# Dilated attention: the inverse of the softmax sums on VectorE or on ScalarE

### What does this kernel compute?

```python
e = jnp.exp(logits - m)
s = jnp.sum(e, axis=-1)
o = jnp.einsum('bnrhqk,bnkrhe->bnqrhe', e, vb)
o = o / s...
lse = m + jnp.log(s)
...
wts = jax.nn.softmax(jnp.stack(lses, axis=0), axis=0)
o_dil = jnp.sum(wts[..., None] * jnp.stack(outs, axis=0), axis=0)
```

### What was edited?

The two passes over the sums on ScalarE (logarithm, then exponential of its negative) go; VectorE takes the reciprocal of the sums from PSUM into the same buffer, just ahead of the product that reads it.

```diff
-            def inverse(pr, unit):
...
-                nc.scalar.wait_ge(p_unit, k + 1)
-                if k >= 2:
-                    nc.scalar.wait_ge(v_amix, k - 1)
-                act_(out=rs[up, k % 2, :], in_=bank(4 + k % 2)[sp_, :], func=AF.Ln).then_inc(a_rln, 1)
-                nc.scalar.wait_ge(a_rln, k + 1)
-                act_(out=rs[up, k % 2, :], in_=rs[up, k % 2, :], func=AF.Exp, scale=-1.0).then_inc(a_rex, 1)
             for pr in range(4):
                 for j in range(NDB):
                     exponential(pr, j)
-                    if j - 2 in UNIT_END:
-                        inverse(pr, UNIT_END.index(j - 2))
-                    if j == 1 and pr > 0:
-                        inverse(pr - 1, 7)
-            inverse(3, 7)
...
                 up = slice(64 * hh, 64 * hh + 64)
-                nc.vector.wait_ge(a_rex, k + 1)
+                sums = slice(64 * (1 - hh), 64 * (1 - hh) + 64)
+                nc.vector.wait_ge(p_unit, k + 1)
+                if k >= 2:
+                    nc.vector.wait_ge(v_amix, k - 1)
+                v.reciprocal(out=rs[up, k % 2, :], in_=bank(4 + k % 2)[sums, :]).then_inc(v_inv, 1)
+                nc.vector.wait_ge(v_inv, k + 1)
                 v.tensor_tensor(out=mixT[up, 4 + pr, c * 512:(c + 1) * 512].rearrange("p (a b r) -> p a b r", b=4, r=4),
                                 in0=bank(4 + k % 2)[up, :].rearrange("p (r b a) -> p a b r", b=4, r=4),
                                 in1=rs[up, k % 2, :].rearrange("p (r b a) -> p a b r", b=4, r=4), op=ALU.mult).then_inc(v_amix, 1)
```

More of the change, by code:

```diff
@@ L282, in build @@
     a_gln, a_gsg = S("a_gln"), S("a_gsg")
-    a_exp, a_rln, a_rex = S("a_exp"), S("a_rln"), S("a_rex")
+    a_exp = S("a_exp")
     a_ess, a_eln, a_ers, a_hsq, a_fb, a_hc, a_hT, a_sg = (S("a_ess"), S("a_eln"), S("a_ers"), S("a_hsq"), S("a_fb"), S("a_hc"), S("a_hT"),
@@ L291, in build @@
     o_zero = S("o_zero")
-    v_one, v_vst, v_dq, v_dk, v_amix = S("v_one"), S("v_vst"), S("v_dq"), S("v_dk"), S("v_amix")
+    v_one, v_vst, v_dq, v_dk, v_inv, v_amix = S("v_one"), S("v_vst"), S("v_dq"), S("v_dk"), S("v_inv"), S("v_amix")
     v_est, v_h, v_hid, v_sgm, v_ple = S("v_est"), S("v_h"), S("v_hid"), S("v_sgm"), S("v_ple")
```

### What does the profiler show before the change?

How to read it: one execution, slowest core, us unless ns; L and a number is a source line. 1 busy time by engine, 2 the same in 40 slices (tenths; PEclk the granted TensorE clock), 3 DMA queues, 4 the chain that set the end, 5 groups by cost and what they waited for, 6 DMA issues and landing times.

```text
span 2126.0 us, 45741 instructions; the slowest of 8 cores (2099.6 to 2126.0 us)
## 1 busy us (share of the span) xinstructions
PE 1961.5 (92%) x18640; PEld 1235.8 (58%) x18640; DVE 852.0 (40%) x1110; ACT 946.6 (45%) x1518; POOL 122.4 (6%) x105
## 2 busy tenths in 40 slices
PE   4997899988999999899989869999989999999997
PEld 2455355543449954797444554555434699449953
DVE  3566333237341045202775653331553400550055
ACT  6448365558330034204753573565673200441164
POOL 2000000000000100100010000000000010001100
PEclk9999899889999999999999998996899999999999
DMA  9930011540458644964456200115415676469723
GB/s 211 190 53 2 1 46 56 80 159 11 69 70 81 72 72 78 116 65 63 127 125 149 41 2 1 46 56 80 159 23 75 72 72 72 78 80 108 75 70 119
DMA packets 261261, 166.19 MB, mean 78 GB/s; under 512 B 191008, under 2 KB 248512, under 8 KB 260800
## 3 DMA queue, kind: packets, MB, share of 16 engines
q0 software_dynamic: 189872, 93.97, 35.6%
q1 hardware_dynamic: 71184, 69.30, 10.2%
HBM read 234.15 MB, written 23.07 MB: 121 GB/s over the span
## 4 chain that ended last, share of the span: by engine, by line
PE 74%; ACT 8%; issue 8%; DVE 6%; DMA 3%; SPq 1%; ACTq 0%; DVEq 0%; POOLq 0%
PE pp L322 52%; PE pp L530 6%; PE pp L560 5%; PE pp L549 4%; PE pp L584 3%; DMA wbA<-w_mlp_out 2%; ACT junk L930 1%; DVE sgm L1303 1%; PE pp L630 1%; PE pp L591 1%; ACT ogg L842 1%; DVE orr L1180 1%; DVE tmp L1268 1%; ACT orr L851 1%; DVE mixT L1184 1%
## 5 line engine op out<-in xcount | busy, mean ns | idle before, releaser
L1283 DVE SCALAR_TENSOR_TENSOR hidT<-pp,sqr 128x512 bf16<-128x512 f32 x256 | 175.3, 690 | 436.9 <-ACT sqr L966 436.9
L966 ACT ACTIVATE sqr<-pp 128x512 f32<-128x512 f32 x256 | 152.6, 597 | 261.5 <-PE pp L322 233.5
L322 PE MATMUL pp<-wbA,hidT 128*128 128x128 bf16 x4096 | 234.2, 220 | 11.4 <-DMA wbA<-w_mlp_out 6.3
L322 PE MATMUL pp<-x2T,wbA 128*128 128x512 bf16 x1024 | 228.0, 383 | 16.0 <-DVE hidT L1283 15.2
L322 PEld LDWEIGHTS pp<-wbA,hidT 128*128 128x128 bf16 x4096 | 231.5, 98 | 13.0 <-issue 12.9
L322 PE MATMUL pp<-wbB,hidT 128*128 128x128 bf16 x4096 | 231.5, 219 | 1.4 <-issue 0.8
L322 PEld LDWEIGHTS pp<-wbB,hidT 128*128 128x128 bf16 x4096 | 229.3, 98 | 1.9 <-issue 1.8
L983 ACT COPY fbuf<-pp 128x512 f32<-128x512 f32 x64 | 37.5, 586 | 423.7 <-PE pp L322 423.7
L322 PE MATMUL pp<-x2T,wbB 128*128 128x512 bf16 x1024 | 223.6, 379 | 0.0
L892 ACT ACTIVATE ebf<-pp 128x1024 bf16<-128x1024 f32 (+1 forms) x120 | 121.2, 1010 | 144.9 <-PE pp L560 144.0
L322 PEld LDWEIGHTS pp<-x2T,wbA 128*128 128x128 bf16 x1024 | 100.7, 99 | 140.1 <-issue 22.8
(11 more groups left out here) (140 smaller groups left out, 2432.1 us busy)
## 6 DMA issues: line engine op xcount, KB each, us to landing
h<-x SPq DMA_DIRECT2D x32, 512.0 KB, 11.7
wbA<-w_mlp_in POOLq DMA_DIRECT2D x16, 1024.0 KB, 10.2
wbB<-w_mlp_in POOLq DMA_DIRECT2D x16, 1024.0 KB, 9.0
wbA<-w_mlp_out POOLq DMA_DIRECT2D x16, 1024.0 KB, 12.4
wbB<-w_mlp_out POOLq DMA_DIRECT2D x16, 1024.0 KB, 11.3
Vn<-v_natural SPq DMA_DIRECT2D x16, 768.0 KB, 5.8
h_between<-h SPq DMA_DIRECT2D x16, 512.0 KB, 2.7
h<-h_between SPq DMA_DIRECT2D x16, 512.0 KB, 11.7
```

Source lines behind the costliest of these rows:

```text
L322: ins = nc.tensor.matmul(ps, lhsT=lhs_list[i], rhs=rhs_list[i], start=(i == 0), stop=(i == n - 1))
L966: act_(out=sqr[:, q % 2, :], in_=bank(HB[q % 4]), func=AF.Square).then_inc(a_hsq, 1)
L1283: v.scalar_tensor_tensor(out=hidT[:, fb * 4 + q // 2, (q % 2) * 512:(q % 2 + 1) * 512], in0=bank(HB[q % 4]), scalar=0.0, in1=sqr[:, q % 2, ...
```

### How fast was the old version?

| what | value |
|---|---|
| time, median of 3 runs | 2125.3 us (2123.62 to 2129.27) |
| the profiled execution | 2127.04 us, span 2126.0 us |
| spans of the 8 cores | 2099.6 to 2126.0 us |
| TensorE busy | 1961.5 us, 92% |
| ScalarE busy | 946.6 us, 45% |
| VectorE busy | 852.0 us, 40% |
| the product into mixT on VectorE (L1225) | 64 times, 65.7 us |
| granted TensorE clock, mean of a core | 0.962 to 0.972 |

### Faster or slower?

Run time went up by 2.4%.

The changed kernel takes 2178.4 us (median), the kernel before 2126.1 us: ratio 1.0243, 95% interval 1.0223 to 1.0263. The profiled execution has a span of 2175.8 us on its slowest core, core 5, against 2126.0 us before, on core 0. The 49.8 us between the two lie in dilated attention, and in these two traces they come in two nearly equal parts.

The account below looks back on a forecast made before the run. TensorE was taken to bound dilated attention. Waits of 5 to 6 us in each of three pairs, some 5 in the fourth and 3 at the end made about 25 us a layer, 50 in all: 2175 us, range 2128 to 2215.

Parts of the forecast that it names:

- terms for waiting: TensorE's waits in dilated attention: 5 to 6 us in each of three pairs, some 5 in the fourth, 3 at the end.
- what the removal gives: Logarithm and exponential off ScalarE in dilated attention: gives back at most some 3 us, at the ends of the two stretches.
- The price of the reciprocal: One 64x512 reciprocal on VectorE: estimated at 4 us, between bounds of one cast, 0.69 us, and eight, 5.5 us.
- the chain behind three casts: VectorE's casts, reciprocal and product for a unit: 7.1 us against 5.55 us until its bank must be free, 1.6 too late.
- Three late units in each of the first three pairs: Some three units wait in each of the first three head pairs of dilated attention, costing 5 to 6 us a pair.
- The step that failed: The sum of TensorE's waits in dilated attention: about 25 us a layer, 50 in all.
- The place of the casts: On VectorE the reciprocal stands in program order behind three casts of the next projection, about 0.69 us each.
- The fourth pair: The head pair of dilated attention without projections: has shorter blocks and loses some 5 us.
- The end of the stretch: End of dilated attention in each layer: adds 3 us.
- the other side: A one-pass reciprocal, 0.69 us, fits VectorE's idle time; kernel ends at 2122 us. Chances: faster 0.05, the same 0.18.
- the page's count: The skill's repeat count of 8 for the reciprocal on VectorE: by eight casts the sum would be over 100 us.

### Why was the prediction right, and where its sum was not?

The time, the direction and the place were right: 2175 us was predicted and 2178.4 measured, 2.4% slower, in dilated attention. But that the number came out so close is luck: terms for waiting that were too large stood for two that were missing, TensorE's clock and most of what the removal gives.

**The main cause.** A reciprocal of 64x512 takes 3.36 us on VectorE, where it stands in series with a product of 1.02 us and with the casts of the next projection. That raises VectorE's work from 18.5 to 45.2 us in a head pair for which TensorE needs 48.0 us, and most of it has to be done between the first and the eighth unit: from the one division to the other it took 33.9 us before and 40.2 us after. So TensorE stands three times in each of the first three pairs and longer at the end of the stage, 22.8 us more in the traced run than before, and after the longest of these waits its granted clock falls to half, so that the same matmuls take another 26.0 us. Three runs show it. With the reciprocal replaced by a copy of 0.69 us the kernel took 2092.8 us. With the casts done by ScalarE and all reciprocals kept it took 2101.5 us, the first two pairs of the traced layer at 48.1 and 48.0 us and at the full clock. With useless matmuls in three waits of each of the first three pairs it took 2134.2 us.

**The price of the reciprocal** was estimated at 4 us, between one cast and eight. It measured 3.36 us, so that the chain behind three casts takes 6.4 us and not 7.1: 0.9 us too late instead of 1.6. This term was too large. The lateness of one unit also passes on to the next, which the prediction did not have: the three waits of a pair are 0.4, 0.7 and 2.9 us.

**Three late units in each of the first three pairs** were right: 18 waits, nine a layer, and all loss in those pairs (with the reciprocal only there the kernel took 2179.7 us, all of the loss). They were put at 5 to 6 us a pair, though three times 1.6 is 4.8; the traced core stands about 4 us a pair.

**The step that failed** is the one that counted standing time alone. It left out that TensorE's clock falls when it stands. The sum had 50 us for waits; 23 us were waits and 26 us the clock. With TensorE kept busy in three waits of a pair the clock stayed at 1.00 in the first three pairs and 45 us came back. The 26 us are a net figure, since the kernel before already lost clock in the third and fourth pair. Where the clock is up almost throughout, the copy in place of the reciprocal (2092.8 us) and the reciprocal with filled waits (2134.2 us) are some 40 us apart: that is what the longer work on VectorE costs by itself. The place of the casts, which the prediction made the reason of the late start, is not the cause by itself: with the casts put behind the reciprocals the kernel took 2175.9 us, because TensorE then waited 12.1 us, not 4.3, for the keys of the next pair. In both orders tried VectorE had too much to do.

**The fourth pair** was said to lose 5 us by its shorter blocks. In the trace of the slowest cores it did, 41.6 against 36.9 us, but not for that reason: with the reciprocal in this pair alone the kernel took as long as before (ratio 0.9999). There VectorE sets a pace of about 32.6 us when TensorE has 0.94 of its clock, and it takes 41.3 us at 0.54.

**The end of the stretch** was put at 3 us a layer; TensorE's wait there grew from 2.8 to 4.9 us, 2.1 us a layer.

**What the removal gives** was put at no more than some 3 us, because TensorE waited only 1.6 us for the products in a part of the trace, and the other side was named as a reciprocal of one pass with 2122 us. This was wrong by some 30 us, again because of the clock: with a copy of 0.69 us in its place the kernel took 2092.8 us, 1.6% less than the kernel before. The prediction counted the waits for products and not the one for ScalarE's exponentials. Waits of 1.03 to 1.69 us for both in the third and fourth pair of the kernel before go with a clock of 0.89 and 0.64 there; the copy leaves 0.2 us for products and 0.8 us for exponentials, has 1.00 in both pairs, and the fourth pair takes 26.2 instead of 36.9 us.

The Trainium skill (VectorE: DVE Perf Modes, section "First, the fixed hardware budget") says that the reciprocal is divided iteratively with a repeat count of 8. No run here shows how the division is worked. What the trace shows is its price: 3355 ns, which is 4.8 casts of 692 ns and not eight, so the page's count cannot be read as one.

### What carries over to other kernels?

Before moving an operation to an idle engine, add up what that engine then has to do in one turn of the loop and set it against the time of the engine that sets the pace: 45.2 of 48.0 us was too much, and 35.1 was not. It need not exceed the turn to be too much, when the work comes in one part of it. An operation's price on another engine is to be measured, as a reciprocal here takes nearly five times a cast of the same length. And a wait of TensorE is to be counted with the clock after it, also one that a change takes away: compare the granted clock and the busy time of the same matmuls, for half of the loss here stood in busy time, where no list of waits shows it.

### What did the runs show of the hardware?

- Standing of 2.85 us was followed by matmuls at half the clock: eight of them 1.01 us, 0.62 us before. In the first pair the fall came on all eight cores, on some at once and on others about a microsecond later; the waits of 0.44 and 0.69 us were not followed by it on the traced core. In the kernel before it came 2 us after a wait of 1.03 us on core 0, and on core 3 the same wait left the clock at 1.00 from 395 to 410 us. So the length of a wait alone does not tell whether the clock falls. The Trainium skill (TensorE: Matmul & The Clock Gate, section "What's actually happening") tells of two states, 1.2 and 2.4 GHz, that follow how busy TensorE has been; the windows agree, with 0.50 and 1.00.
- The changed kernel had the clock at 0.50 through the whole fourth pair on core 5 (41.61 us, TensorE busy 36.62 of it). With matmuls in the waits before that pair it had 0.91 to 0.95 there on all cores, though TensorE was then busy only 21.42 of 32.91 us on the traced core. What decides whether the clock comes back within that pair was not settled.
- Added work made a kernel faster: 108 more matmuls of 128x512 (18 in each of six pairs), and the slowest core's TensorE was busy 1944.2 instead of 1987.5 us.
